# Query and key norms of the last attention: logarithm and exponential on ScalarE instead of square root there and reciprocal on VectorE

## The chip, the cores and the metric

The program runs on one core of a Trainium2 chip. Its time is the device time of one execution in microseconds (us). The kernel before was timed three times: 2210.57, 2218.49 and 2222.55 us, median 2218.49. The engines are named as in the profile: PE is TensorE (PEld its weight loads), ACT is ScalarE, DVE is VectorE, POOL is GpSimd, SP is SyncE.

## The reference

Two blocks over 512 tokens of width 1024. The second block ends with a stick-breaking attention whose queries and keys are normed per head, and that is the part the change touches:

```python
def rms_norm(x, gain):
    xf = x.astype(jnp.float32)
    y = xf * lax.rsqrt(jnp.mean(xf * xf, axis=-1, keepdims=True) + EPS)
    return (y * gain.astype(jnp.float32)).astype(x.dtype)

def shared_kv(h, kv_norm, w_kv, k_gain):
    b_, s_, _ = h.shape
    k, v = jnp.split(rms_norm(h, kv_norm) @ w_kv, 2, axis=-1)
    k = rms_norm(k.reshape(b_, s_, SB_HEADS, SB_DH), k_gain).transpose(0, 2, 1, 3)
    v = v.reshape(b_, s_, SB_HEADS, SB_DH).transpose(0, 2, 1, 3)
    return k, v

def sb_mixer(hn, k_sh, v_sh, w_q, q_gain, w_out):
    b_, s_, _ = hn.shape
    q = rms_norm((hn @ w_q).reshape(b_, s_, SB_HEADS, SB_DH), q_gain).transpose(0, 2, 1, 3)
    o = stick_breaking_attention(q, k_sh, v_sh)
    return o.transpose(0, 2, 1, 3).reshape(b_, s_, SB_DIM).astype(hn.dtype) @ w_out
```

There are 8 heads of 128, so 8 query tiles and 8 key tiles, each of 128 channels by 512 tokens, need 1/sqrt(mean square) of every token.

## The kernel before

Activations are kept with channels on the partitions and the 512 tokens along the row. A dense product is made tile by tile: a weight block of 128 by 1024 comes by DMA into one of eight slots of `ring`, ACT rounds it into `t_whi` (`round_block`, L2706), DVE takes the rest into `t_wlo` (`rest_of_block`, L2779), and PE does three matmuls for each of the eight channel tiles (`three`, L308 to L310), 24 in all for a tile of 128 by 512. `t_whi` and `t_wlo` have two halves, so the block of tile n+2 can only be rounded once PE has finished tile n; the semaphore `used` says so. SP loads the slots ahead, as `blocks_done` frees them.

`last_heads` is the stage around the change. It makes the 8 query tiles (n = 0 to 7), the 8 key tiles (n = 8 to 15) and then the values (n = 16 to 23, where PE goes through all eight banks of PSUM once per weight block). No scheduler orders it: each engine has its own list, written out by hand in the functions `tensor`, `scalar`, `vector` and `gpsimd`.

- PE: the matmuls of tile n. Ahead of tiles 6, 10 and 14, and after tile 15, it also sums the squares of four earlier tiles over the channels, by matmuls with a block of ones (`sums`, L2653). Before the values it waits until all 16 means are read (`mean_read`).
- ACT, in its iteration n, after `used` n+1: copies the tile out of PSUM (L2733), rounds the block for tile n+2 (L2706), squares the tile (L2741), which from tile 4 on waits until the sum that used that buffer is done. After n = 5, 9, 13 and 15 (`sums_after`) it takes four roots in a row (`root`, L2721). Before the first four there is also the root of the token scales of the values (L2744), of 4 columns.
- DVE, in its iteration n: the rest of the block for tile n+2 (L2779); at n = 5, 9, 13 and 15 the four means (mean and epsilon in one instruction, L2807, written to `t_sq`); from n = 6 on `normalise(n - 6)`: the reciprocal of the root (L2785) and the product with tile and gain (L2788).

The functions are shown here with the line numbers of the profile.

Of the kernel before, what the change touches and what calls it, by code (L numbers as in the profile page):

```python
# [17 lines left out]
ACT = mybir.ActivationFunctionType  # L18
# [113 lines left out]
def program(nc, xT, ctxT, stream, experts, small, params, heads8, wdec, table, windows, outT):  # L132
    with ExitStack() as ctx:
# [47 lines left out]
        def col(name, i=0):  # L181
            a = PARAMS.at[name][0] + i
            return par[:, a:a + 1]
# [2439 lines left out]
        def last_heads(row_done, last_row, came):  # L2623
# [16 lines left out]
            roots = [t_places[3][:, n, :] for n in range(8)]  # L2640
# [4 lines left out]
            def bank(n):  # L2645
                return ps[:, PLACES[n % 8], :]
# [52 lines left out]
            def round_block(act, n):  # L2699
                s = (B2 + n) % SLOTS  # L2700
                act.wait_ge(block_in[s], 16 * ((B2 + n) // SLOTS + 1))
                if n == 0:
                    act.wait_ge(row_done, FT - 1)
                if n == 1:
                    act.wait_ge(last_row, KT)
                act.activation(w_hi[:, n % 2, :], ring[:, s, :], ACT.Copy).then_inc(w_rounded, 1)  # L2706

            def round_tile(act, n):
                k = PLACES[n]
                act.wait_ge(came, n + 1)  # L2710
                act.activation(h_hi[:, k, :], res[:, k, :], ACT.Copy, scale=col("attn", KT + k)).then_inc(h_rounded, 1)

            def scalar(act):
                def round_kv(part):
                    for k in part:
                        act.activation(kv_hi[:, k, :], res[:, k, :], ACT.Copy, scale=col("kvn", k)
                                       ).then_inc(h_rounded, 1)

                def root(n):
                    act.wait_ge(mean_read, n + 1)  # L2720
                    act.activation(roots[n % 8], roots[n % 8], ACT.Sqrt).then_inc(rooted, 1)  # L2721
                round_block(act, 0)
                for n in range(KT):
                    round_tile(act, n)
                round_block(act, 1)
                for k in range(KT):
                    act.activation(sq_x[:, k, :], res[:, k, :], ACT.Square).then_inc(x_squared, 1)
                for n in range(BLOCKS):
                    act.wait_ge(used, n + 1)
                    g, j = n // 4, n % 4  # L2730
                    if n < TILES:
                        dst = (Q if g < 2 else K)[:, n % HEADS, :]
                        act.activation(dst, bank(n), ACT.Copy).then_inc(copied, 1)  # L2733
                    if n + 2 < BLOCKS:
                        round_block(act, n + 2)
                    if 1 <= n <= 4:
                        round_kv(range(2 * n - 2, 2 * n))
                    if n < TILES:
                        if g:
                            act.wait_ge(summed, 4 * (g - 1) + j + 1)  # L2740
                        act.activation(sq[:, j, :], bank(n), ACT.Square).then_inc(squared, 1)  # L2741
                    if n == 5:
                        act.wait_ge(x_column, 2)
                        act.activation(x_inv[:, :, 0], x_inv[:, :, 0], ACT.Sqrt).then_inc(x_rooted, 1)  # L2744
                    for m in sums_after.get(n, ()):
                        root(m)
                act.wait_ge(x_rooted, 2)
                for n in range(0, 8, 2):
                    act.activation(mix[:, n, :], ps[:, n, :], ACT.Copy, scale=x_inv[:, n // 2, :]).then_inc(v_kept, 1)

            def rest_of_tile(ve, n):
                k = PLACES[n]
                ve.wait_ge(h_rounded, n + 1)
                ve.scalar_tensor_tensor(h_lo[:, k, :], res[:, k, :], col("attn", KT + k), h_hi[:, k, :].bitcast(F32),  # L2754
                                        ALU.mult, ALU.subtract).then_inc(h_split, 1)

            def vector(ve):
                def rest_of_kv(part):
                    for k in part:
                        ve.wait_ge(h_rounded, KT + k + 1)  # L2760
                        ve.scalar_tensor_tensor(kv_lo[:, k, :], res[:, k, :], col("kvn", k),
                                                kv_hi[:, k, :].bitcast(F32), ALU.mult, ALU.subtract
                                                ).then_inc(h_split, 1)

                def row_scales():
                    ve.wait_ge(x_summed, 1)
                    ve.tensor_scalar(x_mean[:, :], bank(7), 1.0 / D, EPS, ALU.mult, ALU.add).then_inc(x_mean_read, 1)
                    ve.wait_ge(x_mean_read, 1)
                    for n, by in enumerate((P * EPS, EPS)):
                        ve.tensor_scalar(x_eps[:, n, :], x_mean[:, :], by, None, ALU.mult).then_inc(x_eps_set, 1)  # L2770
                    ve.tensor_tensor(x_diag[:, :, :], x_mean[:, :].rearrange("p (t n) -> p t n", t=TT),
                                     ident.unsqueeze(1).to_broadcast([P, TT, P]), ALU.mult).then_inc(x_column, 1)
                    ve.wait_ge(x_column, 1)
                    ve.tensor_reduce(x_inv[:, :, :], x_diag[:, :, :], AX.X, ALU.add).then_inc(x_column, 1)
                    ve.wait_ge(x_eps_set, len((P * EPS, EPS)))

                def rest_of_block(n):
                    ve.wait_ge(w_rounded, n + 1)
                    ve.tensor_tensor(w_lo[:, n % 2, :], ring[:, (B2 + n) % SLOTS, :], w_hi[:, n % 2, :].bitcast(F32),  # L2779
                                     ALU.subtract).then_inc(blocks_done, 1)  # L2780

                def normalise(n):
                    dst, gain = (Q, col("qgain")) if n < HEADS else (K, col("kgain"))
                    ve.wait_ge(rooted, n + 1)
                    ve.reciprocal(roots[n % 8], roots[n % 8]).then_inc(inverted, 1)  # L2785
                    ve.wait_ge(inverted, n + 1)
                    d = dst[:, n % HEADS, :]
                    ve.scalar_tensor_tensor(d, d, gain, roots[n % 8], ALU.mult, ALU.mult).then_inc(normed, 1)  # L2788
                rest_of_tile(ve, KT - 1)
                ve.wait_ge(blocks_done, B2 + 2)  # L2790
                for n in range(BLOCKS):
                    g, j = n // 4, n % 4
                    if n + 2 < BLOCKS:
                        rest_of_block(n + 2)
                    if 1 <= n <= 4:
                        rest_of_kv(range(2 * n - 2, 2 * n))
                    if n == 3:
                        row_scales()
                    if n == 6:
                        ve.wait_ge(x_rooted, 1)  # L2800
                        ve.reciprocal(x_inv[:, :, 0], x_inv[:, :, 0]).then_inc(x_rooted, 1)
                    for m in sums_after.get(n, ()):
                        ve.wait_ge(summed, m + 1)
                        if m >= HEADS:
                            ve.wait_ge(normed, m - HEADS + 1)
                        which = 0 if m < HEADS else 1
                        ve.scalar_tensor_tensor(roots[m % 8], bank(m), (1.0, 1.0 / P)[which], x_eps[:, which, :],  # L2807
                                                ALU.mult, ALU.add).then_inc(mean_read, 1)
                    if 6 <= n < TILES + 6:
                        normalise(n - 6)  # L2810
                ve.wait_ge(used, BLOCKS)
                ve.wait_ge(x_rooted, 2)
                for n in range(1, 8, 2):
                    ve.tensor_scalar(mix[:, n, :], ps[:, n, :], x_inv[:, n // 2, :], None, ALU.mult).then_inc(v_kept, 1)
# [470 lines left out]
```

## Time and profile before

| what | value |
|---|---|
| median of three runs | 2218.49 us (2210.57 to 2222.55) |
| the profiled execution, its own time | 2218.77 us |
| its span, from first to last instruction | 2216.9 us |
| PE busy | 2001.4 us, 90% of the span |
| DVE busy | 978.2 us, 44% |
| ACT busy | 702.2 us, 32% |
| mean granted PE clock | 0.952 |

The span is what the trace covers; 1.9 us of the execution's own time lie around it. Times in the trace count from the span's start. An engine's time there is its own instructions' alone, not its waits. The granted clock is 1.00 for 2.4 GHz and 0.50 for 1.2 GHz. In the names of groups, `Q` and `K` are the buffers of query and key tiles, `hctx` the squares, `t_sq` the eight buffers of means and roots, `t_kvhi` and `t_kvlo` the input of keys and values.

### The profile page before, as it was taken

What the parts mean: (1) busy time and instruction counts of PE and PEld (TensorE: products, weight loads), DVE (VectorE), ACT (ScalarE), POOL (GpSimd) and SP (SyncE); (2) the same over time, 40 slices, a digit from 0 to 9 for tenths busy, and PEclk for the clock granted to TensorE, in tenths of its full rate; (3) what the DMA queues carried; (4) which work ended last, traced back from release to release, by engine and by line L of the source; (5) the groups of instructions that cost most, each with busy time, mean ns of one, the idle gap of its engine ahead of it and who ended that gap; (6) DMA issues with size and microseconds to landing.
All of it is one profiled execution on the core that took longest, in us unless ns stands there. A gap on an engine that the chain in (4) does not pass through costs nothing. (4 is left out here: it accounts for less than half of the span.)

```text
span 2216.9 us, 28816 instructions
## 1 busy us (share of the span) xinstructions
PE 2001.4 (90%) x11270; PEld 1491.2 (67%) x11270; DVE 978.2 (44%) x1379; ACT 702.2 (32%) x1090; POOL 336.2 (15%) x266
## 2 busy tenths in 40 slices
PE   5988994978876999877899999999999989999999
PEld 2766763322224677677878888888777777888887
DVE  3441434211115577767455443333597445333333
ACT  2432232111113444454433222222632543222222
POOL 1332210111113334144231000000200001000000
PEclk9999997989998999989999999999999899999999
DMA  8137026899992122210012222222222012222221
GB/s 347 48 124 275 22 67 257 329 423 426 422 381 81 58 86 94 86 40 22 2 39 95 95 95 94 95 95 95 76 86 67 1 52 91 95 95 95 95 95 48
DMA packets 64276, 287.53 MB, mean 130 GB/s; under 512 B 10248, under 2 KB 11560, under 8 KB 54840
## 3 DMA queue, kind: packets, MB, share of 16 engines
q1 hardware_dynamic: 55376, 271.15, 33.2%
q0 software_dynamic: 6256, 11.03, 1.3%
q10 hardware_dynamic: 2552, 4.05, 0.5%
q8 instruction: 68, 1.11, 0.2%
q14 instruction: 24, 0.20, 0.0%
HBM read 285.10 MB, written 14.71 MB: 135 GB/s over the span
## 5 line engine op out<-in xcount | busy, mean ns | idle before, releaser
L308 PE MATMUL ps<-t_hhi,t_whi 128*128 128x512 f32 x768 | 304.8, 397 | 2.8 <-POOL t_wlo L2690 1.6
L310 PE MATMUL ps<-t_hlo,t_whi 128*128 128x512 f32 x768 | 305.5, 398 | 0.0
L309 PE MATMUL ps<-t_hhi,t_wlo 128*128 128x512 f32 x768 | 305.4, 398 | 0.0
L2488 DVE TENSOR_TENSOR t_wlo<-ring,t_whi 128x1024 fp32r<-128x1024 f32 x132 | 163.9, 1242 | 244.6 <-ACT t_whi L2484 244.6
L2484 ACT ACTIVATE t_whi<-ring 128x1024 fp32r<-128x1024 f32 x132 | 139.3, 1055 | 323.8 <-PE ps L310 323.8
L1513 PE MATMUL ps<-w_up,hgT 128*64 128x512 f32 x576 | 149.3, 672 | 42.8 <-DMA w_up<-experts 42.8
L308 PEld LDWEIGHTS ps<-t_hhi,t_whi 128*128 128x128 f32 x768 | 144.9, 189 | 42.9 <-DVE t_hlo L2754 3.7
L309 PEld LDWEIGHTS ps<-t_hhi,t_wlo 128*128 128x128 f32 x768 | 144.8, 189 | 35.8 <-issue 1.0
L310 PEld LDWEIGHTS ps<-t_hlo,t_whi 128*128 128x128 f32 x768 | 144.7, 188 | 33.0
L308 PE MATMUL ps<-t_ahi,t_whi 128*128 128x512 f32 x352 | 137.1, 390 | 0.0
L309 PE MATMUL ps<-t_ahi,t_wlo 128*128 128x512 f32 x352 | 137.1, 390 | 0.0
L310 PE MATMUL ps<-t_alo,t_whi 128*128 128x512 f32 x352 | 137.1, 389 | 0.0
L1513 PEld LDWEIGHTS ps<-w_up,hgT 128*64 128x64 f32 x576 | 45.1, 153 | 134.4 <-issue 110.4
L308 PE MATMUL ps<-g_hi,g_w 128*128 128x512 f32 x256 | 103.4, 404 | 0.0
L310 PE MATMUL ps<-g_lo,g_w 128*128 128x512 f32 x256 | 102.4, 400 | 0.0
L309 PE MATMUL ps<-g_hi,ring_lo 128*128 128x512 f32 x256 | 100.5, 392 | 0.0
L1786 POOL TENSOR_TENSOR ring_lo<-ring,g_w 128x1024 fp32r<-128x1024 f32 x32 | 77.5, 2431 | 118.4 <-ACT g_w L1806 118.4
L2518 ACT ACTIVATE hctx<-hctx 128x512 f32<-128x512 f32 x44 | 27.8, 632 | 205.6 <-DVE hctx L2567 205.6
L2567 DVE TENSOR_TENSOR hctx<-ps,t_rs 128x512 f32<-128x512 f32 x44 | 30.4, 691 | 102.2 <-PE ps L310 102.2
L309 PEld LDWEIGHTS ps<-t_ahi,t_wlo 128*128 128x128 f32 x352 | 66.1, 188 | 13.8
L308 PEld LDWEIGHTS ps<-t_ahi,t_whi 128*128 128x128 f32 x352 | 66.1, 188 | 13.7
L310 PEld LDWEIGHTS ps<-t_alo,t_whi 128*128 128x128 f32 x352 | 66.1, 188 | 13.6
(563 smaller groups left out, 3709.1 us busy)
## 6 DMA issues: line engine op xcount, KB each, us to landing
ring<-stream SPq DMA_DIRECT2D x276, 512.0 KB, 3.3
w_up<-experts SPq DMA_DIRECT2D x36, 2048.0 KB, 17.9
mix<-experts SPq DMA_DIRECT2D x18, 1024.0 KB, 19.9
hn<-experts SPq DMA_DIRECT2D x18, 1024.0 KB, 21.5
yrow<-y_dram SPq DMA_DIRECT2D x4, 1024.0 KB, 8.2
tab<-table POOLq DMA_DIRECT2D x1, 2528.5 KB, 12.3
res<-xT ACTq DMA_DIRECT2D x1, 2048.0 KB, 18.9
h_dram<-mix SPq DMA_DIRECT2D x4, 512.0 KB, 10.2
```

The source lines that it names most:

```text
L308: pe.matmul(out, w_hi, a_hi, start=start, stop=False)
L309: pe.matmul(out, w_lo, a_hi, start=False, stop=False)
L310: return pe.matmul(out, w_hi, a_lo, start=False, stop=stop)
L1513: m = pe.matmul(ps[half[u], s, :], hgT[:, s, k, half[u]], w_up[:, s, u, k * 512:(k + 1) * 512], start=k == 0, stop=k == KT - 1)
L1786: pool.tensor_tensor(ring_lo[:, s, :], ring[:, s, :], g_w[:, n % 4, :].bitcast(F32), ALU.subtract).then_inc(w_split, 1)
L2484: act.activation(w_hi[:, j % 2, :], ring[:, s, :], ACT.Copy).then_inc(w_rounded, 1)
L2488: ve.tensor_tensor(w_lo[:, j % 2, :], ring[:, (B0 + j) % SLOTS, :], w_hi[:, j % 2, :].bitcast(F32), ALU.subtract).then_inc(blocks_done, 1)
L2518: act.activation(sg[:, p % 4, :], sg[:, p % 4, :], ACT.Silu).then_inc(silu_done, 1)
L2567: ve.tensor_tensor(sg[:, p % 4, :], ps[:, 2 * (p % 4), :], rs[:, :], ALU.mult).then_inc(g_scaled, 1)
```

## The change

ACT now takes the logarithm of mean plus epsilon in place of the root, waits for itself (`rooted`), and takes the exponential of -0.5 times that, which is the inverse root. DVE's reciprocal and its wait for the root go; DVE's wait for `inverted` stays, and ACT now signals it.

```diff
                 def root(n):
                     act.wait_ge(mean_read, n + 1)
-                    act.activation(roots[n % 8], roots[n % 8], ACT.Sqrt).then_inc(rooted, 1)
+                    act.activation(roots[n % 8], roots[n % 8], ACT.Ln).then_inc(rooted, 1)
+                    act.wait_ge(rooted, n + 1)
+                    act.activation(roots[n % 8], roots[n % 8], ACT.Exp, scale=-0.5).then_inc(inverted, 1)
...
                 def normalise(n):
                     dst, gain = (Q, col("qgain")) if n < HEADS else (K, col("kgain"))
-                    ve.wait_ge(rooted, n + 1)
-                    ve.reciprocal(roots[n % 8], roots[n % 8]).then_inc(inverted, 1)
                     ve.wait_ge(inverted, n + 1)
                     d = dst[:, n % HEADS, :]
                     ve.scalar_tensor_tensor(d, d, gain, roots[n % 8], ALU.mult, ALU.mult).then_inc(normed, 1)
```

The table loads of ACT are not written in the source: the build puts them in. On ACT, at the end of iteration n = 5, the program before has one load and then only activations (`sb_inv` is the root of the token scales, `t_sq` the four roots):

```order
L2741 ACTIVATE hctx<-ps 128x512
L2744 ACT_TABLE_LOAD
L2744 ACTIVATE sb_inv<-sb_inv 128x4
L2721 ACTIVATE t_sq<-t_sq 128x512 x4
L2733 ACTIVATE Q<-ps 128x512
L2706 ACTIVATE t_whi<-ring 128x1024
```

The changed program has at the same place (lines are two further on: L2721 is the logarithm, L2723 the exponential):

```order
L2743 ACTIVATE hctx<-ps 128x512
L2746 ACT_TABLE_LOAD
L2746 ACTIVATE sb_inv<-sb_inv 128x4
L2721 ACT_TABLE_LOAD
L2721 ACTIVATE t_sq<-t_sq 128x512
L2723 ACT_TABLE_LOAD
L2723 ACTIVATE t_sq<-t_sq 128x512
...
L2735 ACTIVATE Q<-ps 128x512
L2706 ACTIVATE t_whi<-ring 128x1024
```

The four rows of L2721 and L2723 stand there four times in all, so that every logarithm and every exponential has a load ahead of it: eight loads in a group of four tiles, 32 in the four groups. The copy and the rounding of the next weight block stand behind them. No load is placed before copies or squares.

On DVE the same stage loses one row in each iteration from n = 6 on and is not reordered (here n = 6 to 8):

```order
-L2779 TENSOR_TENSOR t_wlo<-ring,t_whi 128x1024
+L2781 TENSOR_TENSOR t_wlo<-ring,t_whi 128x1024
 L2801 RECIPROCAL sb_inv<-sb_inv 128x4
-L2785 RECIPROCAL t_sq<-t_sq 128x512
 L2788 SCALAR_TENSOR_TENSOR Q<-Q,par,t_sq 128x512
-L2779 TENSOR_TENSOR t_wlo<-ring,t_whi 128x1024
-L2785 RECIPROCAL t_sq<-t_sq 128x512
+L2781 TENSOR_TENSOR t_wlo<-ring,t_whi 128x1024
 L2788 SCALAR_TENSOR_TENSOR Q<-Q,par,t_sq 128x512
```

PE's and POOL's lists are the same in both programs.

## Rows read from the trace of the kernel before

**Rows 1.** the page's first part: busy time, share of span, instructions

```profile
PE 2001.4 (90%) x11270; PEld 1491.2 (67%) x11270; DVE 978.2 (44%) x1379; ACT 702.2 (32%) x1090; POOL 336.2 (15%) x266
```

**Rows 2.** busy time by stretch: length, then PE, PEld, DVE, ACT, POOL, clock, DMA

```profile
1599.00:1661.00 62.00, 62.00 (x254) 47.56 (x253) 53.22 (x40) 27.30 (x42) 0.00 (x0) 1.00 0.24 78
...
1665.50:1667.30 1.80, 0.00 (x0) 0.00 (x0) 1.80 (x4) 1.80 (x4) 0.00 (x0) 1.00 0.69 200
1667.30:1671.50 4.20, 4.18 (x11) 3.31 (x12) 3.98 (x2) 0.63 (x2) 0.00 (x0) 0.59 0.10 39
```

**Rows 3.** groups of instructions, 1567 to 1716: count, busy, mean ns, idle before

```profile
L2785 DVE RECIPROCAL t_sq<-t_sq 128x512 f32<-128x512 f32 x16 | 53.5, 3344 | 0.0
...
L2721 ACT ACTIVATE t_sq<-t_sq 128x512 f32<-128x512 f32 x16 | 9.7, 631 | 4.2 <-DVE t_sq L2807 4.2
```

**Rows 4.** timeline of ACT: start, duration, what [idle before it <- releaser]

```profile
1599.39 1.28 ACT L2744 ACT_TABLE_LOAD   x1
1600.69 0.20 ACT L2744 ACTIVATE sb_inv<-sb_inv 128x4 f32<-128x4 f32 x1
1600.80 2.41 ACT L2721 ACTIVATE t_sq<-t_sq 128x512 f32<-128x512 f32 x4
1605.04 0.60 ACT L2733 ACTIVATE Q<-ps 128x512 f32<-128x512 f32 x1 [1.83 <-PE ps L310]
1605.53 1.05 ACT L2706 ACTIVATE t_whi<-ring 128x1024 fp32r<-128x1024 f32 x1
```

**Rows 5.** timeline of DVE there, rest of the block for the ninth tile

```profile
1606.62 1.23 DVE L2779 TENSOR_TENSOR t_wlo<-ring,t_whi 128x1024 fp32r<-128x1024 f32 x1 [4.08 <-ACT t_whi L2706]
```

**Rows 6.** timeline of PE, first matmul of the ninth tile

```profile
1610.44 0.39 PE L308 MATMUL ps<-t_kvhi,t_whi 128*128 128x512 f32 x1
```

**Rows 7.** timeline of ACT, the three later groups of roots

```profile
1626.56 2.43 ACT L2721 ACTIVATE t_sq<-t_sq 128x512 f32<-128x512 f32 x4 [1.41 <-DVE t_sq L2807]
1630.79 0.60 ACT L2733 ACTIVATE K<-ps 128x512 f32<-128x512 f32 x1 [1.80 <-PE ps L310]
...
1636.36 0.60 ACT L2733 ACTIVATE K<-ps 128x512 f32<-128x512 f32 x1 [3.54 <-PE ps L310]
...
1652.28 2.43 ACT L2721 ACTIVATE t_sq<-t_sq 128x512 f32<-128x512 f32 x4 [1.41 <-DVE t_sq L2807]
...
1663.51 0.59 ACT L2741 ACTIVATE hctx<-ps 128x512 f32<-128x512 f32 x1
1665.50 2.42 ACT L2721 ACTIVATE t_sq<-t_sq 128x512 f32<-128x512 f32 x4 [1.41 <-DVE t_sq L2807]
1674.74 1.06 ACT L2706 ACTIVATE t_whi<-ring 128x1024 fp32r<-128x1024 f32 x1 [6.81 <-PE ps L310]
```

**Rows 8.** timeline of DVE, the last four means

```profile
1664.79 2.48 DVE L2807 SCALAR_TENSOR_TENSOR t_sq<-ps,sb_eps 128x512 f32<-128x512 f32 x4
```

**Rows 9.** timeline of PE, first matmul of the value blocks

```profile
1667.32 0.50 PE L308 MATMUL ps<-t_whi,t_kvhi 128*128 128x512 f32 x1 [1.85 <-DVE t_sq L2807]
```

**Rows 10.** timeline of ACT early on, exponential and logarithm (L566, L568, L573)

```profile
82.27 0.85 ACT L566 ACTIVATE lg<-lg 128x768 f32<-128x768 f32 x1
83.14 1.28 ACT L568 ACT_TABLE_LOAD   x1
84.43 0.85 ACT L568 ACTIVATE lg<-lg 128x768 f32<-128x768 f32 x1
...
97.79 0.63 ACT L573 ACTIVATE qb<-cum 128x512 f32<-128x512 f32 x1
```

**Rows 11.** busy time by stretch around two other pauses of PE

```profile
1795.30:1799.20 3.90, 0.00 (x0) 0.00 (x0) 1.91 (x3) 3.60 (x6) 0.00 (x0) 0.82 0.00 0
1799.20:1804.50 5.30, 5.24 (x12) 4.14 (x13) 5.27 (x8) 3.16 (x6) 0.00 (x0) 0.50 0.31 102
934.80:946.70 11.90, 0.00 (x0) 0.00 (x0) 11.47 (x18) 8.40 (x8) 5.17 (x4) 0.62 0.09 28
946.70:954.60 7.90, 7.13 (x74) 6.49 (x75) 5.63 (x11) 3.71 (x14) 0.13 (x1) 0.50 0.08 26
```

## The prediction, written before the changed kernel was run

> **What bounds the kernel now.** The page's first part comes first: PE is busy for 2001.4 of 2216.9 us, DVE for 978.2, ACT for 702.2 [rows 1]. So time is lost or won where PE waits, and next I cut the stage of the change into stretches. From 1599 to 1661, while tiles 6 to 15 are made, PE is busy for 62.00 of 62.00 us at full clock, DVE for 53.22 and ACT for 27.30 [rows 2]. PE rests once: 1.80 us from 1665.5 to 1667.3, and in the 4.2 us behind that its granted clock is 0.59 on average, part of them at 1.2 GHz and the rest at 2.4. Third, the groups of instructions: 16 reciprocals of 3.344 us (53.5 us) on DVE, with no idle time before them, and 16 roots of 0.631 us on ACT [rows 3]. The reader is to see that DVE is nearly full here, yet PE never waits for a reciprocal: what it waits for at 1667.32 is the means [rows 9].
>
> ACT works in PE's shadow, but it stands between PE and the weights. The chain that gives PE its next block is: copy 1605.04, rounding 1605.53 to 1606.58, rest on DVE 1606.62 to 1607.85 [rows 4, 5], with some 0.06 us to PE: 2.87 us from the start of the copy. The ninth tile, n = 8, starts at 1610.44 [rows 6], 2.6 us after its block was ready. A tile takes 5.57 us (1630.79 to 1636.36, two copies that each follow the end of a tile [rows 7]). The four roots are placed after the rounding for tile n+2 and before the rounding for tile n+3. That is the slack: a group of roots may last until 2.87 us before tile n+3 is due.
>
> **The change, part by part.** Removed: 16 reciprocals, 53.5 us of DVE. DVE's work hides them now; they end nothing PE waits for, so I cost this at 0. Its bounds are 0 and a gain of 3.5 us (the rest of 1.80 us, and 4.2 x (1 - 0.59) = 1.7 us of slow clock behind it [rows 2]), if a free DVE read the last means at once. I take 0: the last four means start at 1664.79, 0.02 us after a rest of a block that follows ACT's rounding, and go back to back [rows 8]; ACT decides, not the reciprocals.
>
> Added on ACT: 16 exponentials and, by the order of the changed program, 32 table loads. A load takes 1.28 us; at 82.27 to 84.43 it begins 0.02 us after the exponential ahead of it ends and the logarithm begins 0.01 us after the load, though that logarithm also waits for the exponential: the load hides that wait. Exponential and logarithm of 768 columns both take 0.85, an exponential of 512 columns 0.63 [rows 10], as the root's 0.631. So one tile costs 2 x (1.28 + 0.63 + 0.03) = 3.88 us, and four 15.5 us, against 2.4 before [rows 4, 7].
>
> The Trainium skill, ScalarE: Activation LUTs, section "What ACT_TABLE_LOAD costs", adds to the load's 1283 ns a drain of about 1380 ns for every switch of set, 2.66 us together. The trace agrees with the first figure and shows no room for the second; by the page one tile would cost 6.6 us instead of 3.88, and the sum would be an estimated 44 us higher.
>
> Now the four groups, each against what PE has in hand.
>
> First group (n = 5). The load of L2744 is at 1599.39 and its root ends at 1600.89 [rows 4]. Four tiles end 15.5 us on, at 1616.4. Plus 2.87 gives 1619.3 for tile 8, due at 1610.44: PE rests 8.8 us.
>
> Second group (n = 9). The first load runs while ACT waits for the means, which came at 1626.56 before [rows 7]; the group then lasts 0.63 + 1.31 + 0.63 + 3 x 3.88 = 14.2 us, to 1640.8 on the clock of the trace before. Plus 2.87 is 1643.7. Tile 12 was due 0.2 us before the copy at 1636.36 (as 1610.44 is before 1610.64 = 1605.04 + 5.6): 7.5 us of rest.
>
> Third group (n = 13). From 1652.28 [rows 7] to 1666.5. Two copies, roundings and squares of 2.05 us each have yet to come for tiles 14 and 15 (0.49 + 0.96 + 0.60), so the last square ends at 1670.6, where it ended at 1663.51 + 0.59 = 1664.10: 6.5 us later. Behind it come the sums, the means and PE's start on the values as now (1667.32): 6.5 us.
>
> Fourth group (n = 15). From 1665.50 + 6.5 = 1672.0 to 1686.2. PE's first value block ends where the rounding at 1674.74 shows it [rows 7], + 6.5 = 1681.2, its second 5.55 later at 1686.8. The third needs rounding and rest (2.4 us): 1688.6. Rest of 1.8 us.
>
> Clock. A rest of PE is paid twice in this trace. After 1.80 us at rest, 1.7 us were lost to the lower level, as above. After 3.9 us the clock was 0.50 for 5.3 us [rows 11], a loss of 5.3/2 = 2.6. After 11.9 us it was 0.50 for 7.9, of which PE was busy 7.13: at most 3.9. A rest of 7 to 9 us lies between; I take 2.6, the value of the last place with the same dense matmuls, and keep 1.7 and 3.9 as bounds. That makes 2 x 2.6 = 5.2 for the first two groups. The third replaces a loss of 1.7 that is paid already: +0.9, which in turn takes 0.9 off the fourth group's rest, since PE reaches its third block later. Of the fourth, 0.9 of rest stay and half of 1.7 for the clock, since rests near 1 us may or may not lower it: 0.9.
>
> Sum: 8.8 + 7.5 + 6.5 = 22.8; + 5.2 = 28.0; + 0.9 = 28.9; + 0.9 + 0.9 = 30.7 us. On the profiled execution's own time, 2218.77 (0.3 us over the median of the three runs), it gives 2249.5 us. Nothing later gives it back: the next stage begins when PE has finished the values, and the weight stream is ahead (DMA share 0.24 [rows 2]). With 1.7 for the clock the sum is 22.8 + 3.4 + 0 + 1.8 = 28.0; with 3.9 it is 22.8 + 7.8 + 2.2 = 32.8, and 1.7 more if the fourth group also lowers the clock: 34.5.
>
> **Rivals.** *A, cover: not slower.* PE holds two tiles when a group starts, 11.1 us with the one in work. A group hides if it ends by 1610.44 - 2.87 = 1607.6 in the first place, 6.7 us after 1600.89. With eight activations of 0.63 (5.0 us) that leaves 1.7 us for eight loads, 0.2 us each; below that the time stays 2218.8, and with DVE's relief reaching the means it could be 2215. It would be so if a load cost its 1.28 us only when the set changes from one not used lately, or if both functions were served by one set and repeats were free. Against it: the loads at L568 and L573 follow close on one another and have 1.28 each [rows 10], and the order has a load before each activation.
>
> The Trainium skill, ScalarE: Activation LUTs, section "Table sets: the hidden batching unit", says that a logarithm and then an exponential need one load, since one set has both. By that rule the group would last 1.3 + 5.0 us and hide, which is A's time of 2218.8. Neither the order here nor the loads between L566 and L568 in the trace follow it.
>
> *B, a longer switch: much slower.* If ACT had to be empty before each of these loads, as it need not be at L568, a switch would cost more than its row shows. For a price I take a load's own length once more, 1.28 us: each group lasts 8 x 1.28 = 10.2 us longer, all of it exposed, so 30.7 + 4 x 10.2 = 71.5 us, 2290. Against it: the gap between a load and the activation ahead of it in my rows is 0.02 us [rows 10].
>
> *C, less exposed.* PE does not lose clock anew and the fourth group hides: 22.8 us, 2241.6. For it: the fourth group's rest is a difference of two sums of 14 us and can vanish with a small error; against it: all rests of 1.8 us and longer in my rows lowered the clock.
>
> **How the numbers follow.** The forecast has 0.80 with its own range 2244 to 2256, the sum's 28 to 34.5 and some us for how runs differ (12 us from lowest to highest before). C has 0.09, B 0.05, A 0.06. The range for 8 in 10 goes from 2239, which takes in C less the scatter, to 2262. A measurement here can tell about 0.5%, 11 us, from no change: slower by over 0.5% is the forecast, B and C less a small part, 0.94; within it most of A, 0.05; faster by more 0.01.
>
> **What would show it.** ACT: 32 more loads of 1.28 us, 32 activations of 0.63 in the stage, ACT busy up by 16 x 0.63 + 32 x 1.28 = 51 us. DVE down by 53.5. PE: rests of 8 to 9, 7 to 8, and about 6.5 us longer than now before the values, each ended by `t_wlo` or the means, the first two with ACT's rounding ahead of it, and each with a clock of 0.50 for some 5 us behind. A fourth rest of 1 us or none. PE's busy time a little up by the slow clock. It is wrong if PE starts tile 8 within 1 us of tile 7's end (A), if a gap over 1 us stands beside a load (B), or if a stretch elsewhere differs by more than a few us.

## The result, and the profile after

The changed kernel takes 2245.97 us (median of four runs, 2244.63 to 2249.43) against 2217.8 us before (four runs, 2210.57 to 2222.55): ratio 1.0137, 95% interval 1.0117 to 1.0157. That is 30 us slower by the ratio and 28 by the medians. The forecast was 2249.5 us.

The page's first part of the changed kernel, to be read against [rows 1]:

```profile
PE 2007.7 (89%) x11270; PEld 1497.0 (67%) x11270; DVE 925.1 (41%) x1363; ACT 753.2 (34%) x1138; POOL 337.1 (15%) x266
```

ACT is busy for 51.0 us more (753.2 against 702.2), DVE for 53.1 less, PE for 6.3 more. The span grew by 30.7 us. PE ran the same 11270 matmuls, so the 6.3 us are the same matmuls at a lower clock, and the other 24.4 us are PE at rest.

The groups of instructions from 1599 to 1720 (count, busy, mean ns, idle before), to be read against [rows 3], show what fills ACT: two sets of 16 loads of 1283 ns and the 16 exponentials, of 631 ns like the root:

```profile
L2721 ACT ACT_TABLE_LOAD x16 | 20.5, 1283 | 0.3
...
L2723 ACT ACT_TABLE_LOAD x16 | 20.5, 1283 | 0.3
...
L2723 ACT ACTIVATE t_sq<-t_sq 128x512 f32<-128x512 f32 x16 | 10.1, 631 | 0.2
```

ACT's timeline of the first group, the place of [rows 4] (start, duration, what):

```profile
1603.30 1.28 ACT L2746 ACT_TABLE_LOAD   x1
1604.60 0.20 ACT L2746 ACTIVATE sb_inv<-sb_inv 128x4 f32<-128x4 f32 x1
1604.82 1.28 ACT L2721 ACT_TABLE_LOAD   x1
1606.11 0.63 ACT L2721 ACTIVATE t_sq<-t_sq 128x512 f32<-128x512 f32 x1
1606.76 1.28 ACT L2723 ACT_TABLE_LOAD   x1
1608.06 0.63 ACT L2723 ACTIVATE t_sq<-t_sq 128x512 f32<-128x512 f32 x1
...
1620.25 0.58 ACT L2735 ACTIVATE Q<-ps 128x512 f32<-128x512 f32 x1
1620.73 1.05 ACT L2706 ACTIVATE t_whi<-ring 128x1024 fp32r<-128x1024 f32 x1
```

Each load starts about 0.02 us after the activation ahead of it and the next activation 0.01 us after the load. From the load at 1604.82 to the copy at 1620.25 it is 15.4 us. Only then come copy and rounding of the next block, and behind them DVE's rest of that block, at 1621.80 where [rows 5] had it at 1606.62:

```profile
1621.80 1.22 DVE L2781 TENSOR_TENSOR t_wlo<-ring,t_whi 128x1024 fp32r<-128x1024 f32 x1 [15.35 <-ACT t_whi L2706]
```

The five places where PE rested in this stage, each by the first matmul behind it; the idle time before it stands in brackets. [rows 6, 9] have the same places before.

```profile
1623.13 0.77 PE L308 MATMUL ps<-t_kvhi,t_whi 128*128 128x512 f32 x1 [8.63 <-issue]
...
1657.71 0.76 PE L308 MATMUL ps<-t_kvhi,t_whi 128*128 128x512 f32 x1 [7.32 <-DVE t_wlo L2781]
...
1692.87 2.04 PE L2653 MATMUL ps<-hctx,tab 128*128 128x512 f32 x2 [4.82 <-ACT hctx L2743]
...
1697.86 0.79 PE L308 MATMUL ps<-t_whi,t_kvhi 128*128 128x512 f32 x1 [1.03 <-DVE t_sq L2807]
...
1712.54 0.50 PE L308 MATMUL ps<-t_whi,t_kvhi 128*128 128x512 f32 x1 [1.83 <-DVE t_wlo L2781]
```

The first row gives "issue" as its releaser, but the rest of the block ends at 1621.80 + 1.22 = 1623.02, 0.1 us ahead of that matmul: it is the same wait as in the second row. The rests are 8.63, 7.32, 4.82 with 1.03, and 1.83 us.

The clock behind three of them, as busy time by stretch (length, then PE, PEld, DVE, ACT, POOL, granted clock, DMA):

```profile
1623.10:1626.00 2.90, 2.87 (x7) 2.32 (x8) 2.51 (x4) 1.08 (x2) 0.00 (x0) 0.50 0.52 181
1657.70:1663.50 5.80, 5.79 (x14) 4.54 (x15) 2.41 (x3) 1.02 (x2) 0.00 (x0) 0.50 0.58 181
1712.50:1717.00 4.50, 4.46 (x19) 3.67 (x20) 2.45 (x3) 0.00 (x0) 0.00 (x0) 1.00 0.64 191
```

After rests of 8.6 and 7.3 us PE starts at 0.50 and stays there for 2.9 and 5.8 us; after the rest of 1.8 us ahead of 1712.5 it runs at 1.00.

Times inside this stage are best counted between two events that every version has: the root of the token scales at the head of the first group (1600.69 before, 1604.60 after) and the first product of the values with their scales at the end (1713.62 and 1746.19):

```profile
1713.62 2.42 ACT L2749 ACTIVATE mix<-ps,sb_inv 128x512 f32<-128x512 f32 x4 [10.09 <-PE ps L310]
```

```profile
1746.19 2.42 ACT L2751 ACTIVATE mix<-ps,sb_inv 128x512 f32<-128x512 f32 x4 [10.09 <-PE ps L310]
```

Between them lie 112.93 us before and 141.59 after: the stage costs 28.7 us more. The changed trace reached the first event 3.9 us late, in code that is the same in both, and gained 1.9 us behind the second. Single executions differ by as much outside the stage: over all the traces of this case the first event lies between 1594.63 and 1607.73 us, and the time behind the second varies by some 6 us, from 497 to 503. So the span's 30.7 us equals the predicted sum by accident.

### The profile page after: what moved, and what is told of

It reads as the page before. It is cut to its first block and busy times, and to the rows that moved or that the text cites. A ratio compares the mean times of both kernels' runs of the same rounds, so it can differ in the third digit from the quotient of the medians.

```text
span 2247.6 us, 28848 instructions
## 1 busy us (share of the span) xinstructions
PE 2007.7 (89%) x11270; PEld 1497.0 (67%) x11270; DVE 925.1 (41%) x1363; ACT 753.2 (34%) x1138; POOL 337.1 (15%) x266
## 5 line engine op out<-in xcount | busy, mean ns | idle before, releaser
L2488 DVE TENSOR_TENSOR t_wlo<-ring,t_whi 128x1024 fp32r<-128x1024 f32 x132 | 163.9, 1242 | 243.7 <-ACT t_whi L2484 243.7
L2781 DVE TENSOR_TENSOR t_wlo<-ring,t_whi 128x1024 fp32r<-128x1024 f32 x22 | 27.6, 1257 | 112.4 <-ACT t_whi L2706 112.4
```

Of the source, the lines that this page charges most:

```text
L2488: ve.tensor_tensor(w_lo[:, j % 2, :], ring[:, (B0 + j) % SLOTS, :], w_hi[:, j % 2, :].bitcast(F32), ALU.subtract).then_inc(blocks_done, 1)
```

## The experiments

All ratios are to the kernel before on the same chip. "Stage" is the time between the two events above in the run's one profiled execution, less the 112.93 us before.

| kernel | ratio, 95% interval | stage, us |
|---|---|---|
| changed kernel | 1.0137 (1.0117 to 1.0157) | +28.7 |
| the loads alone | 1.0100 (1.0082 to 1.0117) | +24.6 |
| half the loads | 1.0025 (1.0012 to 1.0039) | +5.5 |
| by function, 8 loads more | 1.0005 (0.9988 to 1.0022) | +0.4 |
| one set, 1 load more | 1.0002 (0.9991 to 1.0012) | 0.0 |
| no reciprocal | 1.0004 (0.9990 to 1.0018) | 0.0 |
| changed, with the reciprocal back | 1.0136 (1.0110 to 1.0162) | +31.5 |
| 32 loads, spread | 1.0026 (1.0016 to 1.0037) | +3.2 |
| order of the values | 0.9995 (0.9981 to 1.0009), again 0.9991 (0.9979 to 1.0003) | -3.7, -3.7 |
| one set and order of the values | 0.9986 (0.9973 to 1.0000), again 0.9990 (0.9977 to 1.0003) | -3.7, -3.7 |

### The loads alone

```diff
                     act.wait_ge(mean_read, n + 1)
+                    act.preload_act_table_set("natural_log_exp_and_others")
+                    act.preload_act_table_set("sqrt_and_others")
                     act.activation(roots[n % 8], roots[n % 8], ACT.Sqrt).then_inc(rooted, 1)
```

> The kernel before (root on ScalarE, reciprocal on VectorE) with two table loads put ahead of each of the 16 roots: 32 loads more and nothing else. Theory (the loads are exposed behind PE's two tiles in hand): a group of four lasts 4 x (2 x 1.30 + 0.65) = 13.0 us; rests of PE of about 6.3 (or 5.0, if the first load runs before the means come), 6.3, 5.3 and 0.6 us, and 3 to 6 us of slow clock: 21 to 25 us slower than before, ratio about 1.010. Rival (the logarithm and exponential themselves, or something that comes with taking the reciprocal off VectorE, bring the larger part): under 12 us slower, ratio under 1.0055.

Measured: 2241.43 against 2217.67 us, 23.8 us slower. Without a logarithm, an exponential or a reciprocal moved, the loads bring most of it. PE's rests (the rows after which PE goes on):

```profile
1621.95 0.77 PE L308 MATMUL ps<-t_kvhi,t_whi 128*128 128x512 f32 x1 [6.00 <-issue]
...
1655.35 0.77 PE L308 MATMUL ps<-t_kvhi,t_whi 128*128 128x512 f32 x1 [5.99 <-DVE t_wlo L2781]
...
1688.32 1.10 PE L2653 MATMUL ps<-hctx,tab 128*128 128x512 f32 x2 [3.48 <-ACT hctx L2743]
1690.24 2.05 PE L2653 MATMUL ps<-hctx,tab 128*128 128x512 f32 x2 [0.82 <-ACT hctx L2743]
...
1696.57 0.80 PE L308 MATMUL ps<-t_whi,t_kvhi 128*128 128x512 f32 x1 [4.29 <-DVE t_sq L2809]
```

6.00 and 5.99 were expected as 6.3. The fourth, at 1709.92, is 0.29 in place of 0.6. The third place took more than expected: 3.48, 0.82 and 4.29 us, together 8.59, where the kernel before has 1.85 [rows 9]. That is 6.7 us more rest, where 5.3 were expected. The cause shows best in the next run.

### Half the loads

```diff
                     act.wait_ge(mean_read, n + 1)
+                    act.preload_act_table_set("sqrt_and_others")
                     act.activation(roots[n % 8], roots[n % 8], ACT.Sqrt).then_inc(rooted, 1)
```

> The kernel before with one table load ahead of each of the 16 roots: 16 loads more. Theory (a group may last until 2.87 us before the tile is due): a group lasts 4 x 1.94 = 7.8 us, ends 1.1 and 1.0 us late in the first two places and not late in the others: rests of 2 us in all, with 0 to 3.4 us of slow clock: 1 to 5 us slower. Rival (each load costs its share wherever it stands): half of what 32 loads cost, 11 us or more.

Measured: 2224.04 us, 6.4 slower by the medians (ratio 1.0025, 5.5 us; the stage in the trace 5.5). The rival's 11 us lies outside the interval, which reaches from 2.7 to 8.6 us. The theory's 1 to 5 us overlaps it, but the stage's 5.5 lies just above, and for a reason that the theory did not have (below). Half of the loads cost less than a quarter of what all 32 do. One of the 16 loads, and PE's rests:

```profile
1604.56 1.28 ACT L2721 ACT_TABLE_LOAD   x1
```

```profile
1613.17 0.47 PE L308 MATMUL ps<-t_kvhi,t_whi 128*128 128x512 f32 x1 [0.87 <-issue]
...
1639.96 0.47 PE L308 MATMUL ps<-t_kvhi,t_whi 128*128 128x512 f32 x1 [0.83 <-DVE t_wlo L2780]
...
1674.23 0.79 PE L308 MATMUL ps<-t_whi,t_kvhi 128*128 128x512 f32 x1 [4.88 <-DVE t_sq L2808]
```

The first two are 0.87 and 0.83 us where 1.1 and 1.0 were expected, and the clock stayed up behind them. The third was expected at 1.85, as before, and is 4.88. DVE's timeline ahead of it:

```profile
1665.38 1.23 DVE L2780 TENSOR_TENSOR t_wlo<-ring,t_whi 128x1024 fp32r<-128x1024 f32 x1 [3.41 <-ACT t_whi L2706]
1666.52 3.35 DVE L2786 RECIPROCAL t_sq<-t_sq 128x512 f32<-128x512 f32 x1
...
1670.57 1.22 DVE L2780 TENSOR_TENSOR t_wlo<-ring,t_whi 128x1024 fp32r<-128x1024 f32 x1
1671.70 2.48 DVE L2808 SCALAR_TENSOR_TENSOR t_sq<-ps,sb_eps 128x512 f32<-128x512 f32 x4
```

The last square was done at 1667.99 and its sum at 1669.36, but DVE was still in the reciprocal that stands between two rests of blocks: it had been held back by the late block (3.41 us idle for ACT's rounding, which stood behind the loads and roots), and got to the four means only at 1671.70. Here DVE is the bound, and this place gives 3.0 us of the 5.5 (4.88 less 1.85). The reciprocal hides in the kernel before because everything comes on time; it does not hide once ACT is late.

### The changed kernel with the reciprocal back, and the kernel before without it

```diff
                     ve.wait_ge(inverted, n + 1)
+                    ve.reciprocal(roots[n % 8], roots[n % 8]).then_inc(again, 1)
+                    ve.wait_ge(again, n + 1)
                     d = dst[:, n % HEADS, :]
```

> The changed kernel with the 16 reciprocals of VectorE kept, now taken of the exponential's result, so that queries and keys are multiplied by the root. Theory: equal to the changed kernel, 28 to 31 us slower than before; rests of PE of 8.8, 7.5 and about 6.5 us again, and the clock loss behind each between 1.4 and 2.8 us, as it falls in the changed kernel's trace. Rival (taking the reciprocals off VectorE gave something back): a few us more.

Measured: 2246.24 against 2216.23 us. The times can't tell it from the changed kernel (the intervals are 4 to 6 us wide to either side). The traces can: the stage is 144.40 us against 141.59. DVE ahead of the values, and PE's start on them:

```profile
1689.01 1.23 DVE L2782 TENSOR_TENSOR t_wlo<-ring,t_whi 128x1024 fp32r<-128x1024 f32 x1 [9.89 <-ACT t_whi L2707]
1690.15 3.35 DVE L2788 RECIPROCAL t_sq<-t_sq 128x512 f32<-128x512 f32 x1
...
1695.33 2.48 DVE L2810 SCALAR_TENSOR_TENSOR t_sq<-ps,sb_eps 128x512 f32<-128x512 f32 x4
```

```profile
1697.87 0.79 PE L308 MATMUL ps<-t_whi,t_kvhi 128*128 128x512 f32 x1 [4.49 <-DVE t_sq L2810]
```

PE rests 4.49 us there, where the changed kernel has 1.03, and 0.83 where it has 1.83: 2.5 us more, close to the 2.8 of the stage. So taking the reciprocals away gives some 2.5 us back in the changed kernel: by the traces the rival ("a few us more") holds, and not the theory of no difference. In the kernel before it gives nothing:

```diff
                     ve.wait_ge(rooted, n + 1)
-                    ve.reciprocal(roots[n % 8], roots[n % 8]).then_inc(inverted, 1)
-                    ve.wait_ge(inverted, n + 1)
```

> The kernel before without the 16 reciprocals on VectorE; queries and keys are then multiplied by the root and not by its inverse. Theory (the reciprocals lie behind PE's work): equal to before within 1 us. Rival (a free VectorE reads the last means earlier and spares PE's rest before the values): 3.5 us faster, ratio 0.9984.

Measured: 2216.40 against 2216.23 us, stage 0.0. PE's start on the values shows the rest of [rows 9] unchanged:

```profile
1665.43 0.50 PE L308 MATMUL ps<-t_whi,t_kvhi 128*128 128x512 f32 x1 [1.85 <-DVE t_sq L2805]
```

### Fewer loads with the same activations

By function, four logarithms and then four exponentials:

```diff
                     for m in sums_after.get(n, ()):
-                        root(m)
+                        log(m)
+                    for m in sums_after.get(n, ()):
+                        inverse(m)
```

> The changed kernel with the four logarithms of a group first and then its four exponentials: 8 table loads more than before in place of 32, the same 16 logarithms and 16 exponentials. Theory: the first group lasts 2 x 1.30 + 2 x 2.45 = 7.5 us and its block is ready at 1611.3 on the clock of the trace before, 0.8 us late; the other three hide: 0.5 to 3 us slower than before. Rival (the activations cost, not the loads): 20 us or more slower than before.

Measured: 2219.61 against 2217.67 us, ratio 1.0005; the stage 0.4 us longer, where 0.5 to 3 were expected. The rival's 20 us falls. The group is 6.9 us (1601.04 to the copy at 1607.94), since neighbours of one function overlap (four take 2.19 us, where one alone takes 0.63):

```profile
1601.04 1.28 ACT L2721 ACT_TABLE_LOAD   x1
1602.33 2.19 ACT L2721 ACTIVATE t_sq<-t_sq 128x512 f32<-128x512 f32 x4
1604.54 1.28 ACT L2725 ACT_TABLE_LOAD   x1
1605.84 2.20 ACT L2725 ACTIVATE t_sq<-t_sq 128x512 f32<-128x512 f32 x4
1607.94 0.57 ACT L2737 ACTIVATE Q<-ps 128x512 f32<-128x512 f32 x1
```

One set for both, loaded once behind the root of the token scales:

```diff
                         act.activation(x_inv[:, :, 0], x_inv[:, :, 0], ACT.Sqrt).then_inc(x_rooted, 1)
+                        act.preload_act_table_set("natural_log_exp_and_others")
```

> The changed kernel with the set that holds both functions loaded once, ahead of the first group: one table load more than before in place of 32. Theory: the first group lasts 1.3 + 8 x 0.66 = 6.6 us, and its block is ready at 1610.35, just before tile 8 is due at 1610.44; the others hide. Equal to before, from 1 us faster to 1.5 us slower. Rival 1 (the activations cost): 20 us or more slower. Rival 2 (the free VectorE gives something back once the loads are gone): up to 3.5 us faster.

Measured: 2218.16 against 2217.67 us, stage 0.0 us. No load stands in the group any more but the one at its head:

```profile
1602.71 1.28 ACT L2747 ACT_TABLE_LOAD   x1
1604.01 0.63 ACT L2721 ACTIVATE t_sq<-t_sq 128x512 f32<-128x512 f32 x1
1604.67 0.63 ACT L2723 ACTIVATE t_sq<-t_sq 128x512 f32<-128x512 f32 x1
...
1608.76 0.58 ACT L2735 ACTIVATE Q<-ps 128x512 f32<-128x512 f32 x1
```

With logarithm and exponential back to back and 1 load in place of 32, the 28.7 us are gone. The two activations per tile cost nothing, and DVE, free of 53 us, gives nothing back: both rivals of this run fall.

### The same 32 loads, spread

```diff
+            ROOTS_AT = (*range(5, 13), 13, 14, 15, 16, 17, 18, 19, 20)
...
-                    for m in sums_after.get(n, ()):
-                        root(m)
+                    if n in ROOTS_AT:
+                        root(ROOTS_AT.index(n))
```

> The changed kernel with the same 32 loads, 16 logarithms and 16 exponentials, but one tile's pair in each of 16 iterations of ScalarE (n = 5 to 20) in place of four groups of four. Theory (what costs is how long the next rounding is held up, not the number of loads): a pair lasts 3.9 us; copy, rounding, square and pair together 5.9 us against 5.57 us of a tile, so the rounding falls behind by 0.3 us a tile and stays inside the 2.6 us of slack: equal to before within 1.5 us. Rival (a load costs wherever it stands): 28 us slower, as the changed kernel.

Measured: 2221.78 against 2215.68 us, ratio 1.0026 (5.8 us); the stage 3.2 us longer. The rival (28 us) falls, but the expected bound of 1.5 us was too narrow. The stage's excess is in one place, the last square and the means behind it: PE starts the values 2.4 us late (69.02 us behind the first event against 66.63), and the other 0.8 us come behind that, where the clock is 0.50 for 5.2 us of work, against 3.4 in the kernel before. The stage's 3.2 us explain little more than half of the 5.8; the rest lies outside the stage and stays open. ACT at its last wait for a sum and at the last square, then PE ahead of the values:

```profile
1648.02 0.60 ACT L2744 ACTIVATE hctx<-ps 128x512 f32<-128x512 f32 x1 [2.30 <-PE ps L2654]
...
1652.41 0.58 ACT L2736 ACTIVATE K<-ps 128x512 f32<-128x512 f32 x1
...
1665.54 0.59 ACT L2744 ACTIVATE hctx<-ps 128x512 f32<-128x512 f32 x1
```

```profile
1666.27 1.10 PE L2654 MATMUL ps<-hctx,tab 128*128 128x512 f32 x2 [1.99 <-ACT hctx L2744]
...
1669.35 0.80 PE L308 MATMUL ps<-t_whi,t_kvhi 128*128 128x512 f32 x1 [1.98 <-DVE t_sq L2808]
```

This trace is 0.4 us early against the one before. The square that waits for PE's sum (1648.02) is thus on time (1648.36 before). But it has the pair of one tile behind it, so that ACT's next copy comes at 1652.41, where the kernel before has it at 1648.86: 3.9 us late, though its tile had long been ready. Part of that is made up while ACT would have waited for the next tile; the last square starts at 1665.54 where the kernel before had it at 1663.51 [rows 7], 2.4 us late. The blocks of weights still come in time, as expected (PE rests ahead of no tile). The slack of 2.6 us covers them only: nothing covers the last square, whose sum and means PE waits for. I had counted the lag of 0.3 us a tile, and neither the wait for a sum nor that this square has no slack.

### The order of the values

One edit more, apart from the change. PE's rest of 1.85 us before the values [rows 9] is in the kernel before already. PE waits for all 16 means, but the last four sums lie in banks 0 to 3 only (`PLACES` is 4, 5, 6, 7, 0, 1, 2, 3):

```diff
-                pe.wait_ge(mean_read, TILES)
+                pe.wait_ge(mean_read, TILES - 4)
                 for k in range(KT):
                     pe.wait_ge(blocks_done, B2 + TILES + k + 1)
-                    for n in range(8):
+                    for n in PLACES:
+                        if k == 0 and n < 4:
+                            pe.wait_ge(mean_read, TILES - 3 + n)
```

> The kernel before, with PE going through the banks of the values in the order 4, 5, 6, 7, 0, 1, 2, 3 and waiting for the last four means one by one, only where it writes their banks. Theory: the rest of 1.8 us before the values goes and with it the 1.7 us of slow clock behind it: 2 to 4 us faster than before, ratio 0.9984. Rival (PE is made to wait for the weights of the value blocks, or the clock falls all the same): equal to before.

Measured: 2214.11 against 2216.23 us, ratio 0.9995: the time can't tell. A second run:

> The order of the values alone once more, on the kernel before: its stage was 4.8 us shorter in the trace of its first run (the rest of 1.8 us and the slow clock behind it were gone), but its time could not be told from before. 2 to 5 us faster.

Measured: 2214.58 against 2215.68 us, ratio 0.9991. Busy time from 1668 to 1683, around the start of the values at 1671.93:

```profile
1668.00:1683.00 15.00, 15.00 (x60) 10.90 (x59) 13.79 (x11) 5.51 (x8) 0.00 (x0) 1.00 0.29 96
```

PE is busy for all 15 us at full clock, where [rows 2] has a rest and a clock of 0.59. The stage is 3.7 us shorter in both traces, counted between the two events (109.24 against 112.93 us); the 4.8 us in the expectation of the second run doesn't come out between them. 3.5 were forecast, 1.8 of rest and 1.7 of clock.

Both edits together, one set and this order of the values, were run twice as well:

> The one-set form of the changed kernel with that order of the values: 2 to 4 us faster than before, as the order of the values alone, since both leave PE without a wait in this stage.

> One set and the order of the values once more: its first run was 3.5 us faster by the medians. 2 to 5 us faster than before.

Measured: 2212.71 against 2216.23 us and 2213.64 against 2215.68. Four traces of the two versions give -3.7 us for the stage, and all four medians are below before, by 1.1 to 3.5 us; no single interval ends below 1. The gain of the stage is shown, that of the kernel's time is likely and not proved. One set adds nothing to it.

## Why the prediction was right

**Loads as the price.** Right. 32 loads of 1283 ns and pairs of 3.88 us were forecast and are there (3.89 from 1604.82 on; four pairs take 15.4 us). The loads by themselves, with nothing moved, give 24.6 of the 28.7 us. Rival B needed more time at each switch; the 16 exponentials have 0.2 us of idle time before them in all. The Trainium skill, ScalarE: Activation LUTs, section "What ACT_TABLE_LOAD costs", gives the 1283 ns, and the trace agrees; its drain of about 1380 ns beside each load doesn't appear here.

**Rests of PE.** The reasoning "group of four, less the slack until the next rounding is due" gave 8.8, 7.5, 6.5 and 0.9 us. PE's starts in the trace, less the 3.9 us of the stage's late start, are late by 8.8 at tile 8 (1623.13 - 1610.44 - 3.9); then by 7.5 more at tile 12; by 6.2 more at the values; and 1.83 us are at rest in the fourth place, where the list of signs had 1 us or none.

**Clock.** Mis-sized in its parts. I took 2.6 us for each of the first two rests. The sums of the squares behind tile 9 start at 1635.66 against 1621.58, 10.2 us late after the shift: 1.4 us for the first. For the second, ACT's squares behind the next sum are at 1672.65 against 1648.36, 20.4 us late: 20.4 - 10.2 - 7.5 = 2.7 us. The rows, of the kernel before and of the changed one:

```profile
1621.58 3.60 PE L2653 MATMUL ps<-hctx,tab 128*128 128x512 f32 x8
...
1648.36 0.60 ACT L2741 ACTIVATE hctx<-ps 128x512 f32<-128x512 f32 x1 [4.88 <-PE ps L2653]
```

```profile
1635.66 3.59 PE L2653 MATMUL ps<-hctx,tab 128*128 128x512 f32 x8
...
1672.65 0.60 ACT L2743 ACTIVATE hctx<-ps 128x512 f32<-128x512 f32 x1 [4.89 <-PE ps L2653]
```

The bounds were 1.7 and 3.9, and the first lies below. For the third I added 0.9 us, of which at most 0.2 came, which left the fourth rest at 1.8 and not 0.9, as the sum without that term had it; and the clock stayed at 1.00 behind the fourth. Third and fourth place with their clock: 9.2 us forecast (6.5 + 0.9 + 1.8), 8.3 measured. In all 30.7 forecast, 28.7 measured: 1.1 us of the difference are the first two terms for the clock (5.2 against 4.1), 0.9 the third and fourth place.

**The reciprocals at 0.** Right for the sum, with a reason that holds only for the kernel before. There they hide (no change without them). In the changed kernel they would not have: its third rest of 6.2 us took a free DVE for granted, and with the reciprocals back the stage is 2.8 us longer. So it was luck that the sum needed no term for them. One row was also misread on the way: the last four means (1664.79) don't start 0.02 us after the rest of the block, which lasts from 1663.64 to 1664.87, but 0.08 before its end. Nothing hangs on it, as PE's rest is 1.85 us without the reciprocals too. The prediction had asked what the removal gains in the kernel before, and not what keeping it would have cost in the changed one.

**Rival A** (cover) had the right condition. A group of 6.7 us or less hides: one set (6.1 us) costs 0.0 us, by function (6.9) 0.4, and 15.4 costs 28.7. Half the loads (7.7) cost 5.5, of which 3.0 are the wait for DVE before the values. Its way of coming about, that a repeated load is free, falls twice: with the 32 loads in the trace, and with half the loads, where the same set is loaded again and again and each load still takes 1.28 us. One set does hold both functions, but the build didn't choose it by itself; the source has to ask for it. The Trainium skill, ScalarE: Activation LUTs, section "Table sets: the hidden batching unit", promises one load for a logarithm and an exponential; the run with one set agrees, the changed kernel with its 32 does not.

**Rival C** falls with the clock of 0.50 behind both long rests.

## What to carry to other kernels

Before taking an operation of a busy engine to an engine with idle time, read what the build puts ahead of it and where on the new engine's list it stands. Idle share says nothing there: ACT was 44% busy from 1599 to 1661 [rows 2], and still a group of roots could grow by only 4.3 us (from 2.4 to 6.7) before PE waited; the first group grew to 15.4 us, and the 8.7 beyond that came back as 8.8 us of PE's time. Where two functions alternate and the build puts a load ahead of each, load a set that holds both, or sort by function; and where a load must stay, keep it apart from the next. Ask also what the removed work would have cost in the new order: the reciprocal that hid before the change no longer hid once ACT was late.

## What the runs showed of the hardware that was not expected

- The clock lost behind a rest of PE is not set by the rest's length alone. Behind 8.63 us the level of 0.50 lasted 2.9 us of work, behind 7.32 us 5.8 us, and after the same rest of 1.8 us it fell in the kernel before (clock 0.59 over 4.2 us, [rows 2]) and not in the changed one (1.00 over 4.5 us). Behind the same rest in the run with one set it fell as before (0.60 over 4.2 us), and behind the rests of 0.87 and 0.83 us with half the loads it stayed at 1.00.
- Loading a table set again costs the full price. In the run with half the loads all 16 loads name one set, and each takes 1.28 us.
- The stage between the two events repeats to 0.01 us where PE has no rest that differs: 112.93, 112.94 and 112.94 us in three kernels, 109.24, 109.25, 109.24 and 109.23 in four. The times of whole executions spread over 10 us.
